# Mixing attentions: normalising group outputs behind the value products, and one operation per differential unit

**Trace summary.** The page is one execution under the profiler, slowest core; times in us unless marked ns, Lnnn a source line. Parts: engine busy times, 40 slices in busy tenths (PEclk is TensorE's granted clock), DMA queues, the critical chain, the costliest instruction groups (busy, mean ns, idle before and its releaser), DMA issues.

```text
span 1550.5 us, 23649 instructions
## 1 busy us (share of the span) xinstructions
PE 1506.4 (97%) x9919; PEld 1271.2 (82%) x9919; DVE 883.2 (57%) x1255; ACT 711.0 (46%) x1075; POOL 132.0 (9%) x157
## 2 busy tenths in 40 slices
PE   8999999999999999989999999999999998999998
PEld 6888897878888888546778888888878966899998
DVE  5544566567778579678353342333247868555554
ACT  5445744266666354567333212222236457443434
POOL 3000100000000356102100000000002400000000
PEclk9999999999999999889999999999999999999999
DMA  9682358698888633702523232323264350565552
GB/s 312 212 280 82 115 182 275 191 307 283 282 289 265 112 121 105 245 1 13 137 96 126 91 109 82 109 83 101 84 200 131 110 163 1 164 188 172 184 177 68
DMA packets 228946, 242.30 MB, mean 156 GB/s; under 512 B 13096, under 2 KB 222472, under 8 KB 228712
## 3 DMA queue, kind: packets, MB, share of 16 engines
q1 hardware_dynamic: 226704, 238.19, 48.1%
q0 software_dynamic: 1600, 2.37, 1.8%
q10 hardware_dynamic: 536, 0.22, 0.1%
HBM read 239.71 MB, written 1.05 MB: 155 GB/s over the span
## 4 chain that ended last, share of the span: by engine, by line
PE 87%; DVE 8%; ACT 3%; DMA 1%; issue 1%; SPq 1%; DVEq 0%; ACTq 0%
PE bank L819 17%; PE bank L820 17%; PE bank L821 17%; PE score_banks L1369 3%; PE bank L2047 2%; PE bank L2054 2%; PE bank L1403 2%; PE bank L2050 2%; PE score_banks L975 2%; DVE w_lo L808 1%; PE bank L1386 1%; DVE small L1444 1%; PE bank L940 1%; PE bank L941 1%; PE bank L942 1%; PE bank L975 1%
## 5 line engine op out<-in xcount | busy, mean ns | idle before, releaser
L808 DVE TENSOR_TENSOR w_lo<-raw,w_hi 128x2048 fp32r<-128x2048 f32 (+1 forms) x143 | 324.6, 2270 | 230.8 <-ACT w_hi L796 230.2
L819 PE MATMUL bank<-xn_hi,w_hi 128*128 128x256 f32 (+1 forms) x1152 | 383.5, 333 | 2.1 <-DVE w_lo L808 1.1
L821 PE MATMUL bank<-xn_hi,w_lo 128*128 128x256 f32 (+1 forms) x1152 | 380.3, 330 | 0.0
L820 PE MATMUL bank<-xn_lo,w_hi 128*128 128x256 f32 (+1 forms) x1152 | 380.3, 330 | 0.0
L796 ACT ACTIVATE w_hi<-raw 128x2048 fp32r<-128x2048 f32 (+1 forms) x143 | 269.9, 1888 | 182.8 <-PE bank L821 83.4
L819 PEld LDWEIGHTS bank<-xn_hi,w_hi 128*128 128x128 f32 x1152 | 218.8, 190 | 25.8 <-issue 3.7
L821 PEld LDWEIGHTS bank<-xn_hi,w_lo 128*128 128x128 f32 x1152 | 218.8, 190 | 20.2
L820 PEld LDWEIGHTS bank<-xn_lo,w_hi 128*128 128x128 f32 x1152 | 218.9, 190 | 19.8
L1894 DVE SCALAR_TENSOR_TENSOR xT<-bank,mod,xT 128x256 f32<-128x256 f32 x96 | 40.6, 478 | 121.8 <-PE bank L821 99.9
L819 PE MATMUL bank<-hid_hi,w_hi 128*128 128x256 f32 (+1 forms) x328 | 107.8, 329 | 0.6 <-DVE hid_lo L1134 0.6
L820 PE MATMUL bank<-hid_lo,w_hi 128*128 128x256 f32 (+1 forms) x328 | 106.8, 326 | 0.0
(11 more groups left out here) (486 smaller groups left out, 2831.5 us busy)
## 6 DMA issues: line engine op xcount, KB each, us to landing
raw<-in_w_ada SPq DMA_DIRECT2D x48, 1024.0 KB, 5.4
raw<-in_w_in SPq DMA_DIRECT2D x30, 1024.0 KB, 7.5
raw<-in_w_gate SPq DMA_DIRECT2D x22, 1024.0 KB, 5.4
raw<-in_w_up SPq DMA_DIRECT2D x22, 1024.0 KB, 5.3
raw<-in_w_exp_down SPq DMA_DIRECT2D x16, 1024.0 KB, 5.1
raw<-in_w_down SPq DMA_DIRECT2D x16, 1024.0 KB, 5.2
raw<-in_w_out SPq DMA_DIRECT2D x12, 1024.0 KB, 6.3
raw<-in_w_exp_up SPq DMA_DIRECT2D x10, 1024.0 KB, 8.8
```

The lines of the kernel that those rows point to most:

```text
L808: dve.tensor_tensor(w_lo[:, raw_slot[r], 0:k * cols], raw[:, raw_slot[r], 0:k * cols], high_half(name).bitcast(F32), ALU.subtract)\
L819: pe.matmul(o, s_hi, m_hi, start=i == 0, stop=False)
L820: pe.matmul(o, s_hi, m_lo, start=False, stop=False)
L821: last = pe.matmul(o, s_lo, m_hi, start=False, stop=i == n - 1)
```

**Timings so far.**

| | before |
|---|---|
| median of the times | 1545.93 us |
| profiled execution: its own time | 1552.24 us |
| profiled execution: its span | 1550.5 us |
| mean granted TensorE clock | 0.99 |
| PE (TensorE) busy | 1506.4 us, 97% |
| DVE (VectorE) busy | 883.2 us, 57% |
| ACT (ScalarE) busy | 711.0 us, 46% |
| chain that ended last | PE 87%, DVE 8%, ACT 3% |

**Computes.**

```python
def diff_weights(q, k, v, lam):
    s = jnp.einsum('bqhmd,bkhmd->bhmqk', q, k).astype(jnp.float32) * (C_QK_DIM ** -0.5)
    p = jax.nn.softmax(s, axis=-1)
    w = (p[:, :, 0] - lam * p[:, :, 1]).astype(v.dtype)
    return jnp.einsum('bhqk,bkhd->bqhd', w, v)

def diff_out(o, subln_g, lambda_init):
    b, n, h, dv = o.shape
    return (rmsnorm(o, subln_g) * (1.0 - lambda_init)).reshape(b, n, h * dv)

def hybrid_mixer(hx, hc, w_in, w_out, sink, ...):
    ...
    y_a = window_gqa(qa, ka, va, ka_c, va_c, sink)        # softmax with a sink, grouped queries, window mask
    y_b = conformer_conv(ub, conv_w, conv_b, conv_ln_g, conv_ln_b)
    y_c = diff_out(diff_attention_latent(qc, kc, vc, kc_c, vc_c, lam), subln_g, lambda_init)
    y_d = neighbourhood_attn(qd, kd, vd, kd_c, vd_c, rpb)  # softmax with a relative bias
    yx = jnp.concatenate([y_a, y_b, y_c, y_d], axis=-1) @ w_out
    if not ctx_out:
        return yx, None
    yc_a = ctx_attn(qa_c, ka_c, va_c, sink)
    ...
    yc = jnp.concatenate([yc_a, yc_b, yc_c, yc_d], axis=-1) @ w_out
    return yx, yc
```

**Modification.** For A and D the weights are no longer divided by their sums. The exponentials are transposed and multiplied by the values as they are; the reciprocals of the sums are kept for the group's units, spread over rows by eight matmuls into a PSUM bank when the group is done, and multiplied into the group's result, which ScalarE has copied to SBUF as float32. After that come the high part (ScalarE) and the rest (VectorE). For C, with sums r1 and r2 of the two maps, one operation forms e1 - lam (r1/r2) e2, with the factor computed on one column; the missing 1/r1 is left to the sub-norm, whose eps is multiplied by r1 squared for it. The sub-norm has one more step in the plan, the layer norm of the first layer starts one step earlier, and the output projection's first tile takes C's chunks first.

```diff
-MIXED_CHUNKS = ((0, 1, 4, 5, 6, 7, 2, 3), (0, 1, 6, 7, 4, 5, 2, 3))
+MIXED_CHUNKS = ((4, 5, 0, 1, 6, 7, 2, 3), (4, 5, 0, 1, 6, 7, 2, 3))
...
+        first_sums = small[:, 60:68]
+        spread_moment = small[:, 74:82]
+        own_shares = lambda g, j, n=2: small[:, 112 + g["no"] % 2 * 8 + 2 * j:112 + g["no"] % 2 * 8 + 2 * j + n]
+        late_out = lambda g: rstd3[:, 0 if g[0] == "A" else 1, :]
...
-            pe.wait_ge(*normed.at((("subln", l, 0), 0)))
+            pe.wait_ge(*normed.at(("group", ("A", l, 0))))
...
+                        if m == 1 and c == 0:
+                            pe.wait_ge(*dve_out.at(("group", ("A", l, 0))))
...
-                        pe.wait_ge(*probs_ready.at(p["p"]))
+                        pe.wait_ge(*(exp_ready.at(p["s"]) if late(unit["group"]) else probs_ready.at(p["p"])))
...
-                        if emptied[0] in ("cross", "A", "D"):
+                        if emptied[0] == "cross":
...
+                        total = first_sums[:, unit["j"]:unit["j"] + 1] if unit["group"][0] == "C" and s == unit["s"][0] else rsum(s)
                         last = act.activation(prob(s)[:, 0:nk], score_bank(unit, s)[:, 0:nk], ACT.Exp, bias=nmax(s),
-                                              accum_out=rsum(s))
+                                              accum_out=total)
...
-                if i >= 4 and units[i - 4]["last"] and units[i - 4]["group"][0] in ("cross", "A", "D"):
+                if i >= 4 and units[i - 4]["last"] and units[i - 4]["group"][0] == "cross":
...
-                    own.ready(dve.reciprocal(rinv(s0, n), rsum(s0, n)))
-                    for p in unit["parts"]:
+                    if late(unit["group"]):
+                        ins = dve.reciprocal(own_shares(groups[unit["group"]], unit["j"]), rsum(s0, n))
+                        if unit["last"]:
+                            ins.then_inc(*shares_ready.mark(unit["group"]))
+                    elif unit["group"][0] == "C":
+                        own.ready(dve.reciprocal(rinv(s0 + 1), rsum(s0 + 1)))
+                        own.ready(dve.scalar_tensor_tensor(out=rinv(s0), in0=first_sums[:, unit["j"]:unit["j"] + 1],
+                                                           scalar=rinv(s0 + 1), in1=lam[:, unit["group"][1]:unit["group"][1] + 1],
+                                                           op0=ALU.mult, op1=ALU.mult))
+                    else:
+                        own.ready(dve.reciprocal(rinv(s0, n), rsum(s0, n)))
+                    for p in [] if late(unit["group"]) else unit["parts"]:
                         s = p["s"]
                         if p["lam"] is None:
                             dve.tensor_scalar(prob(s)[:, 0:nk], prob(s)[:, 0:nk], rinv(s), None, ALU.mult)\
                                .then_inc(*probs_ready.mark(p["p"]))
                         else:
-                            l = p["lam"]
-                            own.ready(dve.tensor_scalar(prob(s + 1)[:, 0:nk], prob(s + 1)[:, 0:nk], rinv(s + 1),
-                                                        lam[:, l:l + 1], ALU.mult, ALU.mult))
-                            dve.scalar_tensor_tensor(out=prob(s)[:, 0:nk], in0=prob(s)[:, 0:nk], scalar=rinv(s),
-                                                     in1=prob(s + 1)[:, 0:nk], op0=ALU.mult, op1=ALU.add)\
+                            dve.scalar_tensor_tensor(out=prob(s)[:, 0:nk], in0=prob(s + 1)[:, 0:nk], scalar=rinv(s),
+                                                     in1=prob(s)[:, 0:nk], op0=ALU.mult, op1=ALU.add)\
                                .then_inc(*probs_ready.mark(p["p"]))
...
+            elif late(g):
+                if g[1:] == (0, 0):
+                    act.wait_ge(*dve_out.at(("group", (g[0], 0, 1))))
+                act.activation(late_out(g), bank[groups[g]["bank"]][:, :], ACT.Copy).then_inc(*act_out.mark(("group", g)))
...
+            def with_eps(dve):
+                own = Step(dve, dve_step)
+                own.ready(dve.tensor_tensor(spread_moment, first_sums, first_sums, ALU.mult))
+                dve.wait_ge(*moment_ready.at(name))
+                dve.scalar_tensor_tensor(out=spread_moment, in0=spread_moment, scalar=EPS, in1=MIX_MOMENT[:, 0:8],
+                                         op0=ALU.mult, op1=ALU.add).then_inc(*moment_spread.mark(name))
+
+            def guess(act):
+                own = Step(act, act_step)
+                act.wait_ge(*moment_spread.at(name))
+                own.ready(act.activation(sub_r, spread_moment, ACT.Ln))
+                act.activation(sub_r, sub_r, ACT.Exp, scale=-0.5).then_inc(*guess_ready.mark(name))
+
             def rstd(dve):
-                dve_columns_rstd(dve, name, MIX_MOMENT[:, 0:8], sub_r, sub_t)
+                own = Step(dve, dve_step)
+                dve.wait_ge(*guess_ready.at(name))
+                own.ready(dve.tensor_tensor(sub_t, sub_r, sub_r, ALU.mult))
+                own.ready(dve.tensor_tensor(sub_t, sub_t, spread_moment, ALU.mult))
+                own.ready(dve.tensor_scalar(sub_t, sub_t, -0.5, 1.5, ALU.mult, ALU.add))
+                dve.tensor_tensor(sub_r, sub_r, sub_t, ALU.mult).then_inc(*rstd_ready.mark(name))
...
-            plan(l, "act", turn, lambda act: act_columns_guess(act, name, MIX_MOMENT[:, 0:8], sub_r))
-            plan(l, "dve", turn + 1, rstd)
-            plan(l, "pe", turn + 2, across)
-            plan(l, "dve", turn + 3, scale)
-            plan(l, "act", turn + 3, high)
-            plan(l, "dve", turn + 4, low)
+            plan(l, "dve", turn, with_eps)
+            plan(l, "act", turn + 1, guess)
+            plan(l, "dve", turn + 2, rstd)
+            plan(l, "pe", turn + 3, across)
+            plan(l, "dve", turn + 4, scale)
+            plan(l, "act", turn + 4, high)
+            plan(l, "dve", turn + 5, low)
+
+        def plan_shares(l, kind, s, step, where, after):
+
+            g = (kind, l, s)
+            wide = lambda v: v.rearrange("p (c t) -> p c t", c=2)
+            hi, lo = (v[:, {"A": 0, "D": 6}[kind]:{"A": 2, "D": 8}[kind], s * S:(s + 1) * S] for v in (xn_hi, xn_lo))
+
+            def spread_shares(pe):
+                pe.wait_ge(*shares_ready.at(g))
+                for sig, key in after:
+                    pe.wait_ge(*sig.at(key))
+                for unit in [u for u in mix_units[l] if u["group"] == g]:
+                    for p in unit["parts"]:
+                        rows_at, c0 = p["at"]
+                        last = pe.matmul(where[rows_at, c0:c0 + P], own_shares(groups[g], unit["j"])[:, p["sub"]:p["sub"] + 1]
+                                         .broadcast_to([P, HD]), ident, start=True, stop=True, skip_group_check=True)
+                last.then_inc(*spread.mark(("group", g)))
+
+            def scale(dve):
+                dve.wait_ge(*spread.at(("group", g)))
+                dve.wait_ge(*act_out.at(("group", g)))
+                dve.tensor_tensor(late_out(g), late_out(g), where[:, :], ALU.mult).then_inc(*normed.mark(("group", g)))
+
+            def high(act):
+                act.wait_ge(*normed.at(("group", g)))
+                act.activation(hi, wide(late_out(g)), ACT.Copy).then_inc(*xhi_ready.mark(("group", g)))
+
+            def low(dve):
+                dve.wait_ge(*xhi_ready.at(("group", g)))
+                dve.tensor_tensor(lo, wide(late_out(g)), hi.bitcast(F32), ALU.subtract).then_inc(*dve_out.mark(("group", g)))
+
+            plan(l, "pe", step, spread_shares)
+            plan(l, "dve", step, scale)
+            plan(l, "act", step + 1, high)
+            plan(l, "dve", step + 1, low)
...
+                if l == 0:
+                    pe.wait_ge(*normed.at(("group", ("D", 0, 1))))
...
+        plan_shares(0, "A", 1, 17, MIX_MOMENT, [(normed, (("subln", 0, 1), 0))])
+        plan_shares(0, "D", 1, 19, MIX_MOMENT, [(normed, ("group", ("A", 0, 1)))])
+        plan_layernorm(0, 21)
+        plan_subln(0, 27, 0, 28)
+        plan_shares(0, "A", 0, 33, MIX_MOMENT, [(normed, (("subln", 0, 0), 0))])
+        plan_shares(0, "D", 0, 34, bank[2], [])
         plan_layernorm(1, 6)
-        plan_subln(1, 12, 0, 13)
+        plan_subln(1, 11, 0, 12)
+        plan_shares(1, "A", 0, 17, MIX_MOMENT, [(normed, (("subln", 1, 0), 0))])
+        plan_shares(1, "D", 0, 18, bank[2], [])
```

More of the change, by code:

```diff
@@ L1 @@
+import collections
 from contextlib import ExitStack
@@ L447, in mixer_program @@
         probs_ready = signal("probs_ready")
+        shares_ready = signal("shares_ready")
+        moment_spread = signal("moment_spread")
         probs_turned = signal("probs_turned")
@@ L522, in scores, with part @@
             return dict(qk=qk, nk=nk, extra=extra)
-        def part(sub, o, vals, lam=None):
-            return dict(sub=sub, pv=[(o, vals)], lam=lam)
+        def part(sub, o, vals, lam=None, at=None):
+            return dict(sub=sub, pv=[(o, vals)], lam=lam, at=at)
         groups = {}
@@ L536, in head_rows, with place @@
```

(19 more changed lines are left out.)

**Outcome.** Change in run time: +0.23%.

The change made the kernel slower. Over 22 runs each the median went from 1546.79 to 1552.57 us; the ratio is 1.0023 with a 95% interval of 1.0013 to 1.0033, which is 3.6 us (2.0 to 5.1). The forecast was 1536.5 us. The profiled execution took 1553.97 us (span 1552.3) against 1552.24 (span 1550.5) before. The profiled execution of before lies 5 us above its median, so a difference between the two traces counts here only where its cause is seen in the rows.

The account below looks back on a forecast made before the run. VectorE was taken to set the pace in the differential units, TensorE in those with the neighbourhood bias. The terms -5.5 - 6 - 3 + 4 + 4 - 3 gave -9.5 us: 1536.5 us, range 1528 to 1546.

Parts of the forecast that it names:

- The tail: Behind the last value products: a multiplication, one more copy and the spread add some 2 us per layer, 4 in both.
- The differential units: In 16 differential units with 512 keys: a 0.56 us scaling becomes a 0.2 us column operation, saving about 5.5 us.
- The end of the units: From last row maximum to last value products: 8.35 us becomes an estimated 5, saving 3 us per layer, 6 in both.
- The spreadings: Six groups each spread their reciprocals by eight matmuls, 0.98 us; four lie inside busy TensorE, adding 4 us.
- The start of the A units: Where the units outside the differential ones begin: another 1.5 us saved per layer, 3 in both.
- The D units: Units with the neighbourhood bias: TensorE busy for the whole 16.00 us stretch, so VectorE's dropped work buys nothing.
- The clock in the first layer: First layer, 675 to 698 us, TensorE at 0.70 granted clock: full recovery about 7 us, 3 us counted as gain.
- The other side: ScalarE and TensorE limit the differential units, tail costs 4 us a layer, clock falls elsewhere: 1551 us; slower given 0.11.

**Why the prediction was wrong.**

**The main cause.** The kernel became slower because the last attention group's result (D) reaches the output projection late, in both layers. After the change ScalarE's list holds D's high part behind the layer norm's sigmoid and its table loads of 1.28 us each, and VectorE's list holds D's multiplication behind A's rest. TensorE waited 2.44 and 2.91 us for that chunk, and behind the wait its granted clock was half for some 3.5 and 5.9 us. The projection's first tile grew from 10.8 to 15.2 us and from 6.8 to 11.9 us, 9.5 us in all. With only the order of the plan changed, so that D comes ahead of the sigmoid and of A's rest, the kernel took 0.9979 of the time before (0.9967 to 0.9991) in place of 1.0023.

**The tail: the step that turned the sign.** The prediction put the work behind the last value products at some 2 us per layer, 4 us in both: the spreading of the reciprocals, one multiplication and one more copy. Those are about that long: 0.87, 0.69 and 0.60 us. What it left out is what else stands between them in the engines' lists: before the change D's copy was issued in the attention loop, ahead of the sigmoid; after it, it belongs to a planned step in which the sigmoid had been registered first. The term measured 9.5 us, and 0.9 us with the order of the plan mended. With products that nobody needs put into the waits, the chunk still late, the tiles took 4.3 us less than in the change (the kernel 1.0005 of the time before, 0.9992 to 1.0019), so of the 9.5 us about 5 are wait and about 4 are clock.

**The table loads in that tail.** Each load took 1.28 us; the first began 0.02 us behind the end of the operation ahead of it, and the sigmoid started 0.01 us behind the load. The Trainium skill, "ScalarE: Activation LUTs", section "What ACT_TABLE_LOAD costs", gives 1.283 us for the load and another 1.38 us of drain for each switch. The first agrees with the trace; the second does not show in it, since the load begins at 1314.82 us and the sigmoid at 1316.11. By the Trainium skill's sum the two switches would take an estimated 5.3 us; in the rows they take 2.6 us. Not all of that delayed D: in the second layer its multiplication ended only when the first load was over, so it waited 1.94 us, for the sigmoid and the second load (2.37 us in the first layer).

**The differential units: right sign, much too large.** The prediction took 0.35 us for each of 16 units, 5.5 us, because the second map's scaling stood on the chain of waits. It left the chain as forecast, and a column operation of 0.23 us came in its place. But the chain before has that scaling in only four of the second layer's eight units (at 1260.53, 1266.01, 1271.52 and 1278.08 us), and four times 0.33 us is 1.3 us, not eight times. The measured gain is near that: in the second layer's stretch of eight units, at full clock, VectorE's work fell by 2.2 us and the stretch by 1.1 us (26.1 to 25.0). TensorE had been busy for 23.76 of the 26.1 us, so no more than 2.3 us were there to be had. The kernel with only the differential units and their sub-norm changed took 0.9987 of the time before (0.9975 to 1.0000), some 2 us.

**The end of the units: nothing came.** The prediction expected 3 us per layer between the last scores and the last value products, since two normalisations and a wait for VectorE went. In the second layer the stretch from the last scores to the projection's first product is 11.5 us before and after. TensorE had been busy for 10.05 of it already, with the backlog of transposes and value products of the last units; the idle 1.45 us were filled by the two spreadings of 0.87 us each. The prediction's estimate of 5 us that remain counted one unit's path and not TensorE's backlog.

**The spreadings: about as counted.** The prediction put 0.98 us on each of six, by a row that it took for the same form; that row (L1703 of the kernel before) is the sub-norm's mean squares. The sub-norm's spreading took 0.87 us, and so did each of the new ones at full clock. TensorE's busy time grew by 7.3 us in all.

**The start of the A units: smaller.** 1.5 us per layer were expected, 0.95 us measured in the second (11.85 to 10.90 us).

**The D units: right.** TensorE was said to be busy throughout, so that nothing is won there: 13.05 us before, 13.00 after, while VectorE's work fell from 10.38 to 7.37 us.

**The clock in the first layer: open.** 3 us were counted for a clock held up in the first layer. In the profile before, the granted clock was 0.50 from 680 to 690 us, and it is 1.00 there in the profiles of the changed kernel and its four variants. Against that, the clock moved elsewhere from one execution to the next: from 640 to 650 us it was 0.62 before, 0.86 after and 0.63 in the kernel with the mended order. The profiled execution of before had a mean granted clock of 0.990 and took 1552.24 us. Of 33 executions of that kernel, 22 had 0.995 or 0.996 and took 1544.65 to 1548.06 us, and 11 had 0.988 to 0.993 and took 1548.62 to 1554.46 us. So the term was read from an execution with a lower clock than most and taken off a median that most likely holds little of it. What the change itself did to the clock there no run shows.

**The other side.** The sentence on the other side, 1551 us by a longer tail of 4 us a layer and a clock that falls in a new place, is close to what happened; it was given 0.11. It named the longer tail and the fallen clock, but not the order of the lists that made them. The sum failed twice. The tail was put at 4 us and measured 9.5. And gains of about 13.5 us net were expected in the units and the clock, less the spreadings; the kernel with the order mended is 3.3 us faster than before with 0.9 us still lost in its tiles, so some 4 us are there.

**What to carry to other kernels.**

When work moves from a loop into a planned list, read each in-order engine's list around its new place: what stands ahead of it, how long that is, table loads included, and which engine waits behind. Count how often an operation stands on the chain, not how often it runs, and look at the idle time of the next busiest engine in that very stretch: here it was 2.3 us, and 1.1 us was won. Behind the last item of a pipeline, where every engine waits for one result, a wait of TensorE can cost nearly twice its length when the clock falls behind it: here 5.35 us of waiting became 9.5 us.

**What the runs showed of the hardware.**

An idle gap of 2.44 us of TensorE was followed by about 3.5 us at half the granted clock, one of 2.91 us by 5.9 us at half; gaps of 0.5 us at the same place (the kernel before, second layer), of 0.72 and 0.33 us (with unneeded products put into the wait), and of 2.09 us (the changed kernel, ahead of the value products at 1288.78 us) were followed by none. With only A and D changed the gaps of 2.44 and 2.91 us came again, each with half the granted clock behind it. Keeping TensorE at work on products that nobody needs, 1.88 and 2.74 us of them, was worth 4.3 us of tile time in two layers.
